# Reordering the opening of an eight-core hybrid layer: first projection block ahead of the filter's taps

### What is the reference?

```python
def hyena_filters(L, fw1, fb1, fw2, fb2, fw3, ffreq):
    ...
    h = jnp.sin(freq * (feats @ fw1.astype(f32) + fb1.astype(f32)))
    h = jnp.sin(freq * (h @ fw2.astype(f32) + fb2.astype(f32)))
    h = (h @ fw3.astype(f32)).reshape(L, 2, 2, D_HY)
    deltas = jnp.linspace(DECAY_SLOW, DECAY_FAST, D_HY, dtype=f32)
    h = h * jnp.exp(-t[:, None] * deltas)[:, None, None, :]
    fwd = h[:, :, 0]
    bwd = h[1:, :, 1][::-1]
    k = jnp.concatenate([fwd, jnp.zeros((1, 2, D_HY), f32), bwd], axis=0)
    k = k * lax.rsqrt(jnp.sum(k * k, axis=0, keepdims=True) + EPS)
    return jnp.fft.rfft(k, axis=0)

def trunk_layer(x, mod, rg_h0, reset, lp):
    ...
    h = rmsnorm(x, n1) * (1 + sc1) + sh1
    u = h @ w_in
    u_hy, u_fn, u_rx, u_ry, u_g = jnp.split(u, SPLITS, axis=-1)
    kf = hyena_filters(L, fw1, fb1, fw2, fb2, fw3, ffreq)
    y_a = hyena_branch(u_hy, hcw, hcb, kf, hbias).astype(dt) @ w_a
    y_b = fnet_branch(u_fn).astype(dt) @ w_b
    ...
    x = x + g1 * ((ga * y_a + gb * y_b + gc * y_c) @ w_o)
    h = rmsnorm(x, n2) * (1 + sc2) + sh2
    gt, up = jnp.split(h @ w_gu, 2, axis=-1)
    x = x + g2 * ((jax.nn.silu(gt) * up) @ w_down)
    ...
```

### What does the change do?

The first block `blk 0` is issued ahead of the first filter unit's taps on TensorE; `w3` and `w3l` go from the middle of the modulation tiles to behind `h` and the projections; two modulation units of the second group go ahead of the taps, and the later ones each move two steps earlier. The decay is loaded behind the last `fp` tile instead of behind the third, and the transform constants `fwd` wait for the third `fp` product instead of for the first 16 modulation tiles. `OPEN` is the ring of the `G` and `fp` products. The work done is the same.

```diff
--- before.py
+++ after.py
@@ -320,16 +320,17 @@
         s += ([("xn", j + 1)] if j + 1 < NL else []) + [("xt", j), ("ga", j)]
         s += [("f1", 0)] if j == 0 else [("f1r", j - 1)] if j < 6 else []
         s += [("ada", 0, j - 5)] if j >= 5 else []
-    s += [("gb", 4), ("f1s", 0), ("ada", 0, 3), ("gb", 5), ("ada", 0, 4), ("w3", 0), ("gb", 6), ("ada", 0, 5)]
-    s += [("w3l", 0), ("gb", 7), ("ada", 0, 6), ("ada", 0, 7), ("gs", 0), ("h", 0), ("fp", 0), ("fp", 1), ("split", 0)]
-    s += [("taps", 0, 0), ("fp", 2), ("fp", 3), ("taps", 0, 1), ("split", 1), ("sq", 0, 1)]
+    s += [("gb", 4), ("f1s", 0), ("ada", 0, 3), ("gb", 5), ("ada", 0, 4), ("gb", 6), ("ada", 0, 5)]
+    s += [("gb", 7), ("ada", 0, 6), ("ada", 0, 7), ("gs", 0), ("h", 0), ("fp", 0), ("fp", 1), ("split", 0), ("fp", 2)]
+    s += [("fp", 3), ("w3", 0), ("ada", 1, 0), ("w3l", 0), ("split", 1), ("ada", 1, 1), ("blk", 0)]
+    s += [("taps", 0, 0), ("taps", 0, 1), ("sq", 0, 1)]
     due = []
     for n in range(BLOCKS):
         u, step = divmod(n, 4)
         s += [("nrm", u)] if step == 1 else [("kc", u)] if step == 2 else []
         s += ([("conv", n - 1)] if n else []) + ([("brow", u)] if step == 1 else [])
         s += [("bf", n)] + ([("sq", u, 0)] if step == 0 else [])
-        s += ([("split", n + 1)] if 0 < n < BLOCKS - 1 else []) + [("blk", n)] + due
+        s += ([("split", n + 1)] if 0 < n < BLOCKS - 1 else []) + ([("blk", n)] if n else []) + due
         due = [("K", n)]
         if step == 3 and u + 1 < len(UNITS):
             s += [("taps", u + 1, 0), ("taps", u + 1, 1), ("sq", u + 1, 1)]
@@ -339,8 +340,8 @@
             s.append(("hown", 0))
         if n in (7, 9, 11):
             s.append(("sp", (n - 7) // 2))
-        q, kk = 1 + n // KD, n % KD
-        s.append(("ada", q, kk))
+        q, kk = 1 + (n + 2) // KD, (n + 2) % KD
+        s += [("ada", q, kk)] if q < MOD_GROUPS else []
     return s + [("conv", BLOCKS - 1)] + due
 
 
@@ -679,7 +680,7 @@
                     stream_to(TILE["ada", 2 * (KD * i + rest[0]) + 1] + 1)
                 if kind in ("fp", "split"):
                     stream_to(TILE["fn" if kind == "fp" else kind, i] + 1)
-                if kind == "fp" and i == 2:
+                if kind == "fp" and i == 3:
                     sp.dma_start(decay[:], dr["decay"][0]).then_inc(decay_in, 16)
                 if kind == "gs":
                     sp.dma_start(fn_ch[:], dr["fn_ch"]).then_inc(fn_in, 16)
@@ -748,7 +749,7 @@
 
         @block.gpsimd
         def _(pool):
-            pool.wait_ge(ada_used, 2 * KD)
+            OPEN.filled(pool, ("fp", 2))
             pool.dma_start(fwd[:], dr["fwd"]).then_inc(const_in, 16)
             for kind, i, *_ in PH1:
                 if kind == "conv":
```

### What did one profiled run look like?

One profiled execution on the slowest core, in us unless ns is written; L12 is line 12 of the kernel. 1 busy time (PEld: TensorE's weight loads), 2 busy tenths in 40 slices (PEclk: granted clock), 3 DMA queues, 4 the chain that ended last, 5 costly groups with the idle time before them and its releaser, 6 DMA issues.

```text
span 1027.5 us, 11362 instructions; the slowest of 8 cores (978.3 to 1027.5 us)
## 1 busy us (share of the span) xinstructions
PE 891.8 (87%) x4256; PEld 788.1 (77%) x4256; DVE 608.3 (59%) x1003; ACT 310.2 (30%) x554; POOL 22.3 (2%) x45
## 2 busy tenths in 40 slices
PE   1999999799799698658789878589799989999995
PEld 0666888588588587657689767489699989999994
DVE  2698987967988987175777897867713120000002
ACT  3536322212322312253576647572000010000001
POOL 0000000000000000000000000000000000000000
PEclk9988989789789788777888868798888888888888
DMA  8387352463434345794338334117236546655651
GB/s 257 137 255 238 123 159 98 163 190 108 159 117 144 132 139 180 240 292 165 114 122 269 138 123 141 64 46 233 81 110 190 190 154 192 198 187 189 187 193 50
DMA packets 54530, 166.13 MB, mean 162 GB/s; under 512 B 5990, under 2 KB 16699, under 8 KB 53580
## 3 DMA queue, kind: packets, MB, share of 16 engines
q1 hardware_dynamic: 38716, 129.88, 40.1%
q0 software_dynamic: 5904, 26.09, 7.2%
q10 hardware_dynamic: 9856, 9.44, 2.6%
HBM read 146.85 MB, written 18.53 MB: 161 GB/s over the span
## 4 chain that ended last, share of the span: by engine, by line
PE 63%; DVE 21%; ACT 6%; DMA 5%; issue 4%; DVEq 1%; SPq 1%; ACTq 0%
PE ps L908 25%; PE ps L1021 6%; PE ps L783 5%; PE ps L784 5%; PE ps L785 5%; PE ps L881 5%; PE ps L966 3%; DMA raw<-in_weights 2%; DVE temps L1475 2%; PE ps L830 2%; DVE temps L1476 2%; DVE taps L1295 2%; PE ps L823 2%; DVE spec L1484 1%; DMA u_in<-scratch_u_s 1%
## 5 line engine op out<-in xcount | busy, mean ns | idle before, releaser
L908 PE MATMUL ps<-h,raw 128*128 128x171 f32 x704 | 125.5, 346 | 2.8 <-DVE h L1586 2.8
L908 PEld LDWEIGHTS ps<-h,raw 128*128 128x128 f32 x704 | 122.3, 219 | 3.7 <-issue 3.0
L908 PE MATMUL ps<-h_own,raw 128*128 128x171 f32 (+1 forms) x576 | 102.4, 348 | 19.1 <-DMA raw<-in_weights 14.9
L908 PEld LDWEIGHTS ps<-h_own,raw 128*128 128x128 f32 x576 | 100.4, 221 | 20.5 <-DMA raw<-in_weights 15.5
L783 PE MATMUL ps<-h_hi,w_hi 128*128 128x512 f32 x256 | 109.4, 427 | 0.4
L785 PE MATMUL ps<-h_hi,w_lo 128*128 128x512 f32 x256 | 107.6, 420 | 0.0
L784 PE MATMUL ps<-h_lo,w_hi 128*128 128x512 f32 x256 | 107.5, 420 | 0.0
L1601 DVE TENSOR_TENSOR acts<-acts,ps 128x171 f32<-128x171 f32 x22 | 7.3, 332 | 164.1 <-PE ps L908 164.1
L1140 ACT ACTIVATE kst<-ps 128x512 f32<-128x512 f32 (+1 forms) x40 | 22.2, 555 | 169.7 <-PE ps L881 162.0
L943 PE MATMUL ps<-ab,fwd 128*128 128x256 f32 x256 | 64.0, 414 | 4.6 <-DVEq L1477 4.6
L881 PE MATMUL ps<-ab,fwd 128*128 128x256 f32 x256 | 67.4, 425 | 0.0
(11 more groups left out here) (220 smaller groups left out, 1366.1 us busy)
## 6 DMA issues: line engine op xcount, KB each, us to landing
raw<-in_weights SPq DMA_DIRECT2D x194, 512.0 KB, 4.0
k_in<-scratch_k_s SPq DMA_DIRECT2D x36, 256.0 KB, 3.7
scratch_u_s<-u_out POOLq DMA_DIRECT2D x16, 512.0 KB, 3.4
scratch_k_s<-kst ACTq DMA_DIRECT2D x32, 256.0 KB, 3.9
r_mats<-in_r_mats POOLq DMA_DIRECT2D x8, 896.0 KB, 5.3
x_tok<-in_x SPq DMA_DIRECT2D x8, 512.0 KB, 14.7
x_new<-scratch_u_s POOLq DMA_DIRECT2D x8, 512.0 KB, 4.2
xr<-scratch_u_s POOLq DMA_DIRECT2D x8, 512.0 KB, 4.0
```

The lines of the kernel that those rows point to most:

```text
L908: ins = mm(ring.place(u)[:, 0:width], w_at(k), x_at(k), start=k == 0, stop=k == count - 1)
```

### What were the times without the change?

| what | us |
|---|---|
| median of 3 runs (lowest, highest) | 1018.77 (1016.21, 1021.87) |
| the profiled execution's own time | 1029.59 |
| its span on the slowest core | 1027.5 |
| PE busy | 891.8 (87%) |
| DVE busy | 608.3 (59%) |
| ACT busy | 310.2 (30%) |
| mean granted clock of PE, slowest core | 0.840 |

### What was predicted before the run?

TensorE was taken to bound the opening, working almost without a break. A norm 12.5 us later plus 2 us of slow matmuls gave 14.5 us more, so 1033 us, range 1026 to 1039.

### Did it help?

The edit cost 1.6% of the run time.

The changed kernel takes 1036.22 us (median of 4 runs, 1033.5 to 1037.87), the kernel before 1018.29 us in the same comparison (1016.21 to 1021.87): a ratio of 1.016, 95% interval 1.0125 to 1.0194. It is slower by 17.9 us. The profiled execution took 1035.79 us, its slowest core, core 5, spans 1033.7 us.

What follows compares the result with a forecast made beforehand.

Steps and rivals of the forecast that it cites:

- The chain keeps its length and the norm comes 12.5 us later.: At the first norm: the filter's 20.2 us chain, begun at 111.3 us, puts the norm at 131.5 against 118.96.
- The block starts at 98.9 us, VectorE is ready at about 111.: First block starts about 98.9 instead of 103.2 us on its split weights; moved tiles fill VectorE until about 111 us.
- TensorE idles some 10 us and then computes at half the clock, 2 us more.: Around the first norm: TensorE idles some 10 us, then slow matmuls, 0.43 us apart instead of 0.26, add 2 us.
- Nothing gives the delay back.: After the first norm: the second block and all later stages stand behind it, so the 12.5 us delay stays.
- Later loads may cost a few microseconds more.: In the opening: decay and constants load later; if they hold back VectorE's tiles, a few us more.
- The way to the other side: In the opening: x scaled earlier, chain hidden under remaining matmuls, 4.3 us gain kept, 1014.5 us; faster 0.05.

Runs made afterwards that it cites:

- the second profile of before: The kernel before, unchanged, run once more for a trace on the same chip as the changed kernel's repeat run: 1052.81 us.
- the first profile of before: The profile of the unchanged kernel before from the first comparison, whose profiled execution took 1029.59 us.

### Why was the prediction right?

The prediction said 1033 us (1026 to 1039) and slower with a chance of 0.91; measured were 1036.22 us. The main cause is that the filter's 20 us chain of taps, squares, butterfly and sums starts 13 us later, at 111.3 us instead of 98.1 as a mean of the cores, and has lost the first projection block that covered it on TensorE. On the slowest core TensorE then idles 12.94 us ahead of the first norm, where it idled 0.79 us. With that block put ahead of the taps and nothing else changed, the ratio was 1.0138 (1.0065 to 1.021), and the high-clock cores (a mean granted clock of 0.915 or more) took 16.2 us more. The mechanism was right in the main, and several steps around it were not.

- **"The chain keeps its length and the norm comes 12.5 us later."** Right. The chain took 20.0 us from the first tap's eviction to the last sum, 20.2 counted to the norm. The first norm moved from 119.4 to 131.6 us as a mean over the cores, 12.2 us. The forecast puts "nearly all" of the chain under the first block, but 12.1 of 20.2 us is 60%; projections, taps and Fourier products covered the rest.
- **"The block starts at 98.9 us, VectorE is ready at about 111."** As a mean of the cores the block starts at 98.9 us, but by another path. The forecast let the split weights decide, since TensorE was to save 2.0 us of waiting for a late projection tile. That wait was the weight load's, ahead of the first projection, while TensorE waited 1.41 us for ScalarE; on the slowest core both stand in the changed kernel too (2.03 and 1.41 us), and on that core nothing was saved. The end of the projections decides instead, with 0.85 us until ScalarE has evicted the last one. That the time agrees is in part luck: without the 2.0 us, its own subtraction gives 99.0 us, next to the 98.84 of the split weights. On the profiled core the block starts at 101.09 us and VectorE is ready at 112.7 us; that core is 2.3 us behind the mean when the projections start.
- **"TensorE idles some 10 us and then computes at half the clock, 2 us more."** The idle time was undersized: 12.94 us. The forecast's own rows give 13.5 us, from the block's end at 111.0 and 7 us of taps and Fourier products to the norm at 131.5. Its sum does not use this term, so the total did not suffer. The granted clock was 0.50 in the six microseconds behind the idle time, with matmuls 0.43 us apart, and the way from the first norm to the first spectrum grew by 1.8 us as a mean. By the first spectrum the delay is 14.0 us, against 14.5 forecast. The Trainium skill, page "TensorE: Matmul & The Clock Gate", section "Part 1: The HAM clock gate", has the array at 1.2 GHz after idling and at 2.4 GHz when busy; this trace agrees, with 0.50 behind the gap.
- **"Nothing gives the delay back."** Right. From the first to the fourth norm the mean delay of the cores is 12.2, 14.5, 13.3 and 13.3 us. With the block alone moved it is 16.1 us at the first spectrum and 16.6 at the fourth norm, against high-clock cores with nothing but the two loads moved. The 3.4 us between the 14.5 forecast and the 17.9 measured were not traced to one place.
- **"Later loads may cost a few microseconds more."** They did not: moved alone, they changed the high-clock cores by 0.5 us.
- **The way to the other side, an earlier scaling of x once VectorE is rid of the filter's last layer.** It happened in part, and was far too small to save the change. The scaling starts 0.7 us earlier as a mean (76.7 against 77.4 us). When both kernels were traced once more, on one chip, it was 3.0 us (75.2 against 78.2). On the profiled core it is later, as VectorE ends the modulation earlier and then waits 3.08 us for ScalarE's copy of the last Fourier product. The weight sums, 5.9 us of VectorE's work, had thus cost 3 us or less in their old place.
- **What the forecast did not separate.** It named the block's place as the cause and took VectorE's moved work as filling. It is a second cause of the same delay: with the block back in its old place and the rest of the change kept, high-clock cores are still 10.2 us slower, TensorE waiting 10.47 us for the taps' weights. In the changed kernel VectorE waits at most 1.4 us for the first taps, so block and VectorE become ready nearly together. The two costs overlap and do not add.
- **What filling the gap is worth.** With the second block moved into it, the wait ahead of the norm was 2.17 us, but high-clock cores stayed 8.7 us slower than before. TensorE then waited 4.70 us for a weight tile that VectorE, busy 13.7 of 14 us, split late. The Trainium skill, page "Perfetto Trace Analysis", section "Optimization Strategy", asks to start dependencies sooner or to complete them faster; of the two, the order before had the earlier start, with 0.79 us of idle time ahead of the first norm.

### What carries over to other kernels?

Before independent work is put ahead of a long chain on other engines, compare the chain's length with the bottleneck engine's work that is left behind it: here 20 us stood against 7. Start such a chain as early as its inputs allow and keep the large block for its cover. Put a helper engine's extra work where it delays the least: here 5.9 us of weight sums cost at most 3 us ahead of the scaling of x, and behind it they stood in front of the chain. Filling the gap afterwards may return only a part: here 7.5 of 16.2 us. Before a wait is counted as time to be won, look whose wait it is and what the bottleneck engine itself waits for at that moment.

### What did the runs show of the hardware?

The kernel before took 1016 to 1022, 973 to 1068 and 1038 to 1057 us in three measurements, the last two on two different chips. In those its time followed the granted clock: the 973.36 us had every core above 0.92, and the 1067.62 us had cores below 0.80. Besides the half clock behind idle time there is a level of 0.81 that lasts through full work. Core 4 of the second profile of before did 195 matmuls in 50 us at 0.81, with no idle time. Core 6 of the first profile of before, at 1.00, did 66 in 14 us:

```profile
126.00:140.00 14.00, 14.00 (x66) 11.81 (x65) 12.86 (x18) 3.73 (x5) 0.54 (x1) 1.00 0.47 155
```

The Trainium skill, page "TensorE: Matmul & The Clock Gate", section "Seeing it yourself", names a peak-current limiter that takes a whole die to 13/16 of the clock under dense matmuls. The 0.81 agrees with 13/16. The whole die does not: with the loads alone moved, in the profiled execution, cores 0 and 1 ran at 0.81 and cores 2 and 3 of the same die at 1.00, between 130 and 160 us and again between 200 and 240 us of each core's span. Neighbouring pairs of cores (0 and 1, 2 and 3, and so on) went together: in all eight profiles their mean clocks differ by 0.01 or less.

The level also changes what a wait is. In that same profile the wait at the second norm was 4.7 us on the four cores at 0.81 and 7.4 us on the four at 1.00, which fits a chain on VectorE that slower matmuls cover for longer.

On the chip where the parts of the change were measured, spans with a mean clock of 0.915 or more were 136 of 248 for the kernel before, 50 of 80 with the first block alone moved, 66 of 80 with the second block moved into the gap and 74 of 80 with the first block alone put back. Why the last two kernels kept the clock more often stays open. It fits that their ratios read 1.0005 and 1.0016 while their high-clock cores are 8.7 and 10.2 us slower.
